# w_in begun on k tiles 0 to 3 with half of shift and scale; ring slots freed by halves; the last norm by halves on two engines

**Profile.** One profiled execution on the slowest core, in us unless ns is written; L12 is line 12 of the kernel. 1 busy time (PEld: TensorE's weight loads), 2 busy tenths in 40 slices (PEclk: granted clock), 3 DMA queues, 4 the chain that ended last, 5 costly groups with the idle time before them and its releaser, 6 DMA issues.

```text
span 1353.9 us, 20521 instructions
## 1 busy us (share of the span) xinstructions
PE 1235.1 (91%) x7543; PEld 537.6 (40%) x7544; DVE 359.5 (27%) x884; ACT 263.5 (19%) x623; POOL 27.1 (2%) x24
## 2 busy tenths in 40 slices
PE   4899999979999999988889998888899988889995
PEld 1677676643343334323223332232333322323431
DVE  2553777372211121111111121111121111111113
ACT  1444564241111111111111111111111111111111
POOL 0007000000000000000000000000000000000000
PEclk9899999979999999999999999999999999999998
DMA  8988635653999799999997999999799999997994
GB/s 329 349 320 295 218 125 188 247 162 125 396 409 410 284 395 410 409 410 409 410 410 292 410 409 410 409 410 409 317 382 410 410 410 410 410 410 288 410 409 173
DMA packets 138017, 470.42 MB, mean 347 GB/s; under 512 B 9021, under 2 KB 9610, under 8 KB 137866
## 3 DMA queue, kind: packets, MB, share of 16 engines
q1 hardware_dynamic: 137610, 468.93, 89.3%
q10 hardware_dynamic: 384, 1.18, 0.2%
HBM read 469.04 MB, written 1.05 MB: 347 GB/s over the span
## 4 chain that ended last, share of the span: by engine, by line
PE 48%; SPq 27%; DMA 20%; issue 3%; DVE 1%; ACT 1%; DVEq 0%; ACTq 0%
SPq L509 25%; PE ps L900 25%; DMA ring<-in_w_exp_dram 17%; PE pss L648 3%; PE pss L650 2%; PE pss L649 2%; PE pss L830 2%; PE ps L892 2%; PE pss L933 1%; PE ps L648 1%; PE pss L615 1%; DMA ring<-in_w_ada_dram 1%; PE ps L650 1%; PE ps L625 1%; PE ps L649 1%
## 5 line engine op out<-in xcount | busy, mean ns | idle before, releaser
L900 PE MATMUL ps<-ring,xe 128*64 128x512 f32 x2368 | 547.6, 599 | 43.7 <-DMA ring<-in_w_exp_dram 40.9
L900 PEld LDWEIGHTS ps<-ring,xe 128*64 128x64 f32 x2368 | 159.0, 136 | 360.3 <-issue 233.0
L900 PE MATMUL ps<-ring,aT 128*64 128x512 f32 x1184 | 274.0, 598 | 24.9 <-DMA ring<-in_w_exp_dram 24.5
L1805 DVE TENSOR_SCALAR zg<-ps 128x256 f32<-128x256 f32 x74 | 31.4, 425 | 487.6 <-PE ps L900 487.6
L900 PEld LDWEIGHTS ps<-ring,aT 128*64 128x64 f32 x1184 | 80.0, 136 | 185.5 <-issue 144.9
L1291 ACT ACTIVATE sg<-zg 128x256 f32<-128x256 f32 x74 | 30.9, 417 | 442.2 <-DVE zg L1805 442.2
L1833 DVE SCALAR_TENSOR_TENSOR ye_lo<-ps,wslot,ye_hi 128x512 fp32r<-128x512 f32 x37 | 27.8, 751 | 318.7 <-ACT ye_hi L1320 318.7
L1087 ACT ACTIVATE aT<-ps 128x256 f32<-128x256 f32 x74 | 28.4, 384 | 283.1 <-PE ps L924 283.1
L1421 DVE TENSOR_TENSOR p_lo<-ring,p_hi 128x1024 fp32r<-128x1024 f32 x52 | 65.2, 1259 | 57.5 <-ACT p_hi L1087 57.5
L648 PE MATMUL pss<-p_hi,hT_hi 128*128 128x512 f32 x144 | 59.2, 411 | 5.4 <-DVE p_lo L1421 5.4
L1087 ACT ACTIVATE p_hi<-ring 128x1024 fp32r<-128x1024 f32 x52 | 54.6, 1060 | 45.5 <-PE pss L650 30.8
(11 more groups left out here) (277 smaller groups left out, 867.4 us busy)
## 6 DMA issues: line engine op xcount, KB each, us to landing
ring<-in_w_exp_dram SPq DMA_DIRECT2D x384, 1024.0 KB, 18.2
ring<-in_w_in_dram SPq DMA_DIRECT2D x11, 2048.0 KB, 10.8
ring<-in_w_ada_dram SPq DMA_DIRECT2D x10, 2048.0 KB, 8.6
ring<-in_w_proj_a_dram SPq DMA_DIRECT2D x2, 2048.0 KB, 8.4
ring<-in_w_out_dram SPq DMA_DIRECT2D x2, 2048.0 KB, 7.6
gate_w<-in_w_ada_dram SPq DMA_DIRECT2D x2, 2048.0 KB, 10.7
ring<-in_w_proj_b_dram SPq DMA_DIRECT2D x1, 2048.0 KB, 7.5
x<-in_x_dram SPq DMA_DIRECT2D x2, 512.0 KB, 9.8
```

The lines of the kernel that those rows point to most:

```text
L900: last = nc.tensor.matmul(bank(b)[tile * SLOTS:(tile + 1) * SLOTS, :], lhs, rhs[:, cols + tile * COLS:cols + (tile + 1) * COLS], start=sta ...
L1805: nc.vector.tensor_scalar(zg[:, :], z[:, 0:COLS:2], LIMIT, None, ALU.min).then_inc(gate_ready, 1)
```

**Starting point.**

| what | value |
|---|---|
| time, median of 3 | 1358.49 us (1357.9 to 1358.81) |
| profiled execution: its own time, its span | 1356.42 us, 1353.9 us |
| TensorE matmul busy | 1235.1 us, 91% |
| VectorE, ScalarE busy | 359.5 us, 263.5 us |
| mean granted TensorE clock | 0.988 |
| TensorE's only listed waits from 45 to 235 us (for the copies of the gates, line 1165) | 3.5 us in 3 |
| rate of the loads over the span | 347 GB/s |

**Computes.**

```python
def reference(x, c, ...):                     # x: 1 x 256 x 1024, one layer, f32
    mod = silu(c) @ w_ada + b_ada             # w_ada: 1024 x 6144
    sh1, sc1, gt1, sh2, sc2, gt2 = split(mod, 6)
    h = rmsnorm(x, g_pre_mix) * (1 + sc1) + sh1
    z = h @ w_in                              # 1024 x 5632: q, k, v, pool input, two gates
    mixed = (gate_a * attention(q, k, v) @ w_proj_a + gate_b * pool(u) @ w_proj_b) @ w_out
    x = x + gt1 * rmsnorm(mixed, g_post_mix)
    h = rmsnorm(x, g_pre_ffn) * (1 + sc2) + sh2
    f = moe(h)                                # 32 experts, top 4, clamped SwiGLU; 12 MB of weights each
    return x + gt2 * rmsnorm(f, g_post_ffn)
```

**Patch.**

- The order of the first loads becomes adaLN chunks 0 and 2, the first chunk of w_in, then adaLN chunks 1 and 3. Chunks 0 and 2 hold shift and scale of columns 0 to 511, which are k tiles 0 to 3 of h.
- All loads of the ring are issued as two halves (k tiles 0 to 3, then 4 to 7), each with its own semaphore; for chunks that are split, each half waits for its own two quarters.
- TensorE makes rows 0 and 2, runs quarters 0 and 1 of w_in, makes rows 1 and 3, and goes on with quarter 2. The rotary angles and their sine move behind these.
- Gate chunks: TensorE waits for the copies tile by tile, with one product of probabilities and values moved ahead of that wait.
- The last norm works on halves of 512 columns, squares on ScalarE and the gain on VectorE at once on different banks; the root is ScalarE's with one correcting step.

```diff
+MOD_ORDER = [0, 2, 1, 3]
-CHUNKS = ([("ada", b) for b in ADA_COLS] + EARLY + [("in", b) for b in range(Z_EARLY, N_IN)]
+CHUNKS = ([("ada", b) for b in MOD_ORDER[:2]] + EARLY[:1] + [("ada", b) for b in MOD_ORDER[2:]] + EARLY[1:] + [("in", b) for b in range(Z_EARLY, N_IN)]
...
-                    sp.wait_ge(quarter_split, QUARTERS * (SPLIT.index(n) + 1))
+                    sp.wait_ge(quarter_split, QUARTERS * SPLIT.index(n) + 2 * (half + 1))
...
-                sp.dma_start(dst, source(kind, b)).then_inc(slot_loaded[slot_of(n)], 16)
+                src = source(kind, b)
+                for h in range(2):
+                    ks = slice(h * shape // 2, (h + 1) * shape // 2)
+                    if n >= NSLOT:
+                        wait_used(n - NSLOT, h)
+                    sp.dma_start(dst[:, ks, :], src[:, ks, :]).then_inc(slot_loaded[slot_of(n)][h], 16)
...
-            for n in range(len(ADA_COLS)):
-                wait_chunk(n)
-                modulation(n, n).then_inc(mod_done, 1)
-                if n == 1:
-                    for j in range(4):
-                        pe.wait_ge(xn_ready, NT)
-                        turn(xn, x_turned, j, 4 + j)
-                if n >= 1:
-                    first_columns(n - 1)
-            first_columns(len(ADA_COLS) - 1)
+            make_row(0)
+            for j in range(4):
+                pe.wait_ge(xn_ready, NT)
+                turn(xn, x_turned, j, 4 + j)
+            first_columns(0)
+            make_row(1)
+            first_columns(1)
...
             for c in range(Z_EARLY):
                 for quarter in range(QUARTERS):
+                    if c == 0 and quarter == 2:
+                        for j in (2, 3):
+                            make_row(j)
+                            first_columns(j)
...
+                chunk_ends = 0 < i < UNITS and i % QUARTERS == 0
+                if chunk_ends:
+                    values(i - 2)
                 if i < UNITS:
                     late_quarter(i)
...
+            for half in range(2):
+                modulation(half)
+                for j in range(2 * half, 2 * half + 2):
+                    modulate(x_turned, 0, hT_ready, range(2 * j, 2 * j + 2))
+                for j in range(2 * half, 2 * half + 2):
+                    split_rows(j)
+                    if j < Q_RING:
+                        split_rest(j)
+                if half == 0:
+                    make_angles()
...
             for tt in range(NT):
-                dve.wait_ge(y_squared, tt + 1)
-                step(nc.vector.tensor_tensor(y_sb[:, tt, :], ps_s[tt][:, :, :].rearrange("p a b -> p (a b)"),
-                                             gt[:, 1, :], ALU.mult))
-            inverse_rms(st[:, 6:6 + NT], D, EPS)
+                for i, half in enumerate((1, 0)):
+                    own = slice(half * COLS, (half + 1) * COLS)
+                    dve.wait_ge(tile_summed, tt + 1)
+                    if i:
+                        dve.wait_ge(y_squared, 2 * tt + 1)
+                    nc.vector.tensor_tensor(y_sb[:, tt, own], bank(2 * tt + half)[:, :], gt[:, 1, own], ALU.mult
+                                            ).then_inc(y_gained, 1)
```

More of the change, by code:

```diff
@@ L193, in block_kernel @@
         st = sb("st", [P, 16])
+        y_ss = sb("y_ss", [P, NT, 2])
+        y_root = sb("y_root", [P, NT])
         silu_rep = sb("silu_rep", [P, KD, P // TILES])
@@ L337, in block_kernel @@
         unit_loaded = [sem(f"unit{j}_loaded") for j in range(UPI)]
-        slot_loaded = [sem(f"slot{s}_loaded") for s in range(NSLOT)]
+        slot_loaded = [[sem(f"slot{s}_half{h}_loaded") for h in range(2)] for s in range(NSLOT)]
         rows_loaded = sem("rows_loaded")
@@ L465, in block_kernel @@
         stored = sem("stored")
+        y_gained = sem("y_gained")
+        y_mean = sem("y_mean")
+        y_rooted = sem("y_rooted")
         gate_loaded = sem("gate_loaded")
@@ L486, in source, with wait_used @@
                 return A["w_out"][0][:, b * COLS:(b + 1) * COLS].rearrange("(k p) n -> p k n", p=P)
-            def wait_used(n):
+            def wait_used(n, half=1):
                 kind, b = CHUNKS[n]
                 if n in SPLIT:
-                    sp.wait_ge(quarter_split, QUARTERS * (SPLIT.index(n) + 1))
+                    sp.wait_ge(quarter_split, QUARTERS * SPLIT.index(n) + 2 * (half + 1))
                 elif kind == "ada" and b in ADA_COLS:
-                    sp.wait_ge(mod_done, b + 1)
+                    sp.wait_ge(mod_done, MOD_ORDER.index(b) + 1)
                 elif kind == "ada":
@@ L522, in load @@
                 kind, b = CHUNKS[n]
-                if n >= NSLOT:
-                    wait_used(n - NSLOT)
                 shape = KD if kind != "pb" else NG
                 dst = ring[:, slot_of(n), :].rearrange("p (k n) -> p k n", k=shape)
-                sp.dma_start(dst, source(kind, b)).then_inc(slot_loaded[slot_of(n)], 16)
+                src = source(kind, b)
[4 more added lines that the diff above has]
+                    sp.dma_start(dst[:, ks, :], src[:, ks, :]).then_inc(slot_loaded[slot_of(n)][h], 16)
             load(0)
@@ L589, in _ @@
                     load_unit(e, j)
[L590 to L593, removed]
+            for i in range(2 * NT):
+                tt, half = i // 2, i % 2
+                own = slice(half * COLS, (half + 1) * COLS)
+                sp.wait_ge(y_ready, i + 1)
+                sp.dma_start(out[0, tt * P:(tt + 1) * P, own], y_sb[:, tt, own]).then_inc(stored, 16)
+            sp.wait_ge(stored, 16 * 2 * NT)
         @block.tensor
@@ L599, in chunk, with wait_chunk @@
                 return ring[:, slot_of(n), :].rearrange("p (k n) -> p k n", k=k)
-            def wait_chunk(n):
-                pe.wait_ge(slot_loaded[slot_of(n)], 16 * loads_up_to(n))
+            def wait_chunk(n, halves_of=(0, 1)):
+                for h in halves_of:
+                    pe.wait_ge(slot_loaded[slot_of(n)][h], 16 * loads_up_to(n))
             def turn(src, done, group, b):
@@ L622, in modulation @@
                 for turn_ in range(KD // TILES):
+                    if n is not None:
+                        wait_chunk(n, (turn_,))
                     for tile in range(TILES):
-                        k = tile * (KD // TILES) + turn_
+                        k = turn_ * TILES + tile
                         last = nc.tensor.matmul(bank(b)[tile * (P // TILES):(tile + 1) * (P // TILES), :],
@@ L637, in to_columns, with split_quarter @@
                 return last
-            def split_quarter(q, hi, lo, dst):
+            def split_quarter(q, hi, lo, dst, freed=None):
                 quarter = q % QUARTERS
@@ L643, in split_quarter @@
                 for tt in range(NT):
+                    if freed is not None:
+                        pe.wait_ge(gates_copied, freed + tt + 1)
                     rows_of = slice(tt * P, (tt + 1) * P)
@@ L657, in _, with make_row, first_columns @@
             pe.wait_ge(silu_ready, 1)
-            def first_columns(n):
-                pe.wait_ge(row_copied, n + 1)
-                to_columns(mrow[:, n % 2, :], 0, 4 * n).then_inc(row_spread, 1)
-            for n in range(len(ADA_COLS)):
-                wait_chunk(n)
-                modulation(n, n).then_inc(mod_done, 1)
-                if n == 1:
-                    for j in range(4):
-                        pe.wait_ge(xn_ready, NT)
-                        turn(xn, x_turned, j, 4 + j)
-                if n >= 1:
-                    first_columns(n - 1)
-            first_columns(len(ADA_COLS) - 1)
+            def make_row(j):
+                if j:
+                    pe.wait_ge(row_copied, j)
+                modulation(CHUNKS.index(("ada", MOD_ORDER[j])), 1).then_inc(mod_done, 1)
+            def first_columns(j):
+                pe.wait_ge(row_copied, j + 1)
+                to_columns(mrow[:, j % 2, :], 0, 4 * MOD_ORDER[j]).then_inc(row_spread, 1)
+            make_row(0)
[5 more added lines that the diff above has]
+            first_columns(1)
             def later(f):
                 n = CHUNKS.index(("ada", ADA_LATER[f]))
-                wait_chunk(n)
                 if f >= 2:
@@ L692, in _ @@
                         pe.wait_ge(z_copied, NT * (c - 1))
-                    split_quarter(QUARTERS * c + quarter, hT_hi, hT_lo, lambda tt: bank(2 * (c % 2) + tt))
+                    split_quarter(QUARTERS * c + quarter, hT_hi, hT_lo, lambda tt: bank(2 * ((c + 1) % 2) + tt))
                     before_ = AFTER.get(c - 1, [])
@@ L730, in late_quarter @@
             def late_quarter(i):
-                if i % QUARTERS == 0 and i:
-                    pe.wait_ge(gates_copied, NT * i // QUARTERS)
-                split_quarter(LATE_QUARTER + i, hT_hi, hT_lo, lambda tt: bank(6 + tt))
+                split_quarter(LATE_QUARTER + i, hT_hi, hT_lo, lambda tt: bank(6 + tt),
+                              NT * (i // QUARTERS - 1) if i % QUARTERS == 0 and i else None)
```

(99 more changed lines are left out.)

**After the run.** Run time went up by 0.94%.

| | before | after |
|---|---|---|
| median | 1357.9 us, 5 runs (1354.05 to 1358.81) | 1370.08 us, 5 runs (1366.94 to 1370.94) |
| ratio | | 1.0094, 95% interval 1.0079 to 1.0109 |
| span profiled | 1353.9 us | 1368.2 us |

The kernel became slower by 0.94%, some 12 us; 1362.7 us was forecast, with a range up to 1367.5. The following times from the traces, in us from the start of the span, show where the lag arises; a quarter is two k tiles of a chunk of w_in, counted through all chunks, so quarter 4 begins the second chunk and quarter 12 the fourth.

The account below looks back on a forecast made before the run. TensorE was taken to bound the stage from 41 to 235 us, passing w_in delays to the end one for one. Front +8, gates -2, end -1.8 gave +4.2, so 1362.7 us, range 1357.0 to 1367.5.

Parts of the forecast that it names:

- The path through TensorE: Front: TensorE hardly waits from 41 to 235 us, so a delay of w_in reaches the end one for one.
- the early start: First w_in matmul: starts at 34.4 us, 6.4 earlier, as only two adaLN rows precede it.
- two products, their columns, two row copies: Behind the two early quarters: products and columns take 5.8 us of TensorE, uncovered row copies 1.4.
- a second hollow: Before quarter 2: TensorE idle 4.4 us for modulation, four k tiles and split.
- The forecast start of w_in: Front: transposes from 21.8 us, second row and columns to about 30, same VectorE chain, w_in from 34.4 us.
- Quarter 2: First w_in chunk: 11.6 us inserted against 6.4 won, so it starts 5.2 us late.
- a side item: Behind the second hollow: the low clock is invited again, some 1.5 us a quarter.
- the queue's hold: Load queue behind the second half of w_in's first slot: about 15 us idle, costing perhaps 1.5 us at chunk 3.
- the two prices: Front: 6.7 us for late quarter 2 with the low clock, plus 1.5 for the queue, taken as +8.
- The savings: Attention gates and kernel end: about 2 us and about 1.8 us won back.
- Gates: Attention: three waits on gates, 3.5 us in the table, shrink by about 2 us.
- Last norm: Behind the last scatter: products spread over two engines and ScalarE's root save about 1.8 of 12 us.

**Why the prediction was wrong.**

**Outright.** The main cause is the new order of the front. TensorE does two quarters of w_in ahead of the last two adaLN rows, which makes its third quarter (two of the eight k tiles of a chunk) late (55.90 us instead of 47.89), and the load queue stands still until the fourth quarter is split (no byte from 45 to 54 us), so that the fourth chunk of w_in starts at 94.56 us instead of 77.04. With the old order of the front, but the loads by halves, the gates and the last norm as changed, the kernel took 1348.62 us where the kernel before took 1356.37, ratio 0.9949, against 1.0094 as changed: 20 us lie in that order and in the work on other engines that was put back with it. Its pooling stage, the first behind the first seven chunks of w_in, started at 136.03 us, against 137.99 in the kernel before and 157.32 as changed.

**The path through TensorE was right.** In what follows quarters are counted from 0 through all chunks of w_in, a hollow is an idle stretch of TensorE, and a lag is what the changed kernel is behind the kernel before. It was forecast that the early start would be paid for by two products, their columns, two row copies and a second hollow, that TensorE bounds the stage, and that a delay goes through to the end. This is in the trace, but for the stall for loads that is told below: TensorE makes the two rows and their columns from 44.14 to 51.46 us, 7.3 us where 7.2 were forecast, then comes a hollow of 4.45 us where 4.4 were, and of 19.3 us lost up to pooling 17.4 were still there at the first expert product, the rest won by the gates.

**The forecast start of w_in was too early by 2.3 us.** It was put at 34.4 us, 6.4 ahead of before; it was 36.73, 4.1 ahead. TensorE had been idle for 8.34 us before the transposes, and they and the row behind ran at the low clock: the transposes took 3.67 us instead of 1.97, the row 3.52 instead of 1.92. In the kernel before, a row's product of 3.34 us ran right ahead of the transposes and they ran at the high clock. This may be luck in part: with the old front put back a row's product stood ahead of them too, and they took 3.35 us in that profile. Quarter 2 was forecast 5.2 us late and was 8.0.

Keeping TensorE busy with products that nothing reads, ahead of the transposes and in both hollows, on top of a queue kept filled with loads whose destination is free, moved the pooling stage 7.5 us forward (149.25 to 141.76) and the kernel from 1.0047 to 0.999 of the time before; the clock was a third cause, and the forecast had it as a side item. Some 6 of the 7.5 us are the change's own, by estimate, as the kernel before has a slow quarter 0 too, 4.37 us. The Trainium skill, page "TensorE: Matmul & The Clock Gate", Part 1 (The HAM clock gate), says that the array's clock has two levels, set by how busy it has been, and that the same kernel shows different numbers of slow matmuls from run to run. The traces agree: in two kernels with the same instructions up to there, the second row took 1.93 us in one profile, with all rows made ahead of the quarters, and 3.52 in that of the changed kernel.

**The failed step: the queue's hold, priced at 1.5 us, cost 8 to 9.** The forecast saw that the queue would sit idle for about 15 us (it was about 16, from 43 to 59.26 us), and took the loads for nearly able to catch up, without adding up what stood behind the hold. That was 10.4 MB to the end of the fourth chunk: half a chunk, the third chunk, 3.4 MB of shared vectors, one adaLN chunk and the fourth chunk, 1 + 2 + 3.4 + 2 + 2. At the 388 GB/s of 80 to 100 us this is 28 us by estimate, with a chunk of 2,097,152 bytes; from 62 to 70 us, with the vectors behind the third chunk, the loads ran only at 218 to 267 GB/s. Quarter 12, the first of the fourth chunk, started 35 us behind the end of the hold in both kernels traced with it, and so at 94.56 us here. In the changed kernel that is 0.86, 1.65 and 4.15 us of waits, and then a quarter at the low clock for another 1.9. With shared vectors and the third chunk issued ahead of the waiting half the kernel came from 1.0094 to 1.0047 of the time before, and pooling 8.1 us forward. The Trainium skill, page "DMA: Bandwidth & Descriptors", section "Anatomy of one DMA", says that a DMA engine waits on no semaphore, the wait happens on the issuing sequencer before dispatch. The trace agrees: with the issues blocked from 38.7 to 59 us, the load engines moved 0 GB/s from 45 to 54 us.

**The limits stand side by side.** With the rows made ahead of the early quarters alone, quarter 4 started 1.1 us ahead of before, and the kernel was still at 1.0054, by the queue. With the queue filled alone it was at 1.0047, by TensorE. With both, in the best order of the loads that was tried, it was at 1.0001; with the clock kept up ahead of the transposes besides, at 0.9977, and the pooling stage started 0.4 us ahead of the kernel before. Adding the two prices as if they were apart was wrong too: the end of the hold depends on when quarter 3 is split, so late rows lengthen it.

**The savings were nearly right.** Gates: 2 us forecast, 1.9 measured, as the lag fell from 19.3 to 17.4 us. Last norm: 1.8 forecast, 2.0 measured behind the last scatter. Not forecast was a gain of the loads by halves: with the old front put back, w_in started 2.1 us earlier than in the kernel before, at 38.66 us.

**What stays open.** The experts took 1.1 us less in the profile after than in the one before (1037.1 and 1038.2 us), and between 1035.7 and 1039.5 us in the other profiles, with the same code. A part is the clock at the first expert, which took 9.5 us with the old front and 11.4 us in the kernel before; what sets the rest wasn't tried. How the 20 us split exactly between the late rows, the queue and the clock stays open: the parts depend on each other, and the clock was never raised in the changed kernel alone.

**What to carry to other kernels.**

Before work is pulled forward on a queue or an engine that runs in order, ask what then stands behind it: here two early quarters of w_in delayed the two rows that the other quarters needed, and a load that waits for a late event held back every load issued after it. Put loads whose destination is free ahead of a load that has to wait, and follow the queue's free slots to the point where they run dry. An idle stretch of some 4 us of TensorE is to be priced with the slow products behind it, which here cost 1.9 to 2.5 us, roughly half of the stretch again.

**What the runs showed of the hardware.**

A wait of 1.83 us for a half chunk was followed, about 1.5 us after TensorE had resumed, by some 3.5 us of matmuls 0.427 us apart instead of 0.227, in the run that filled the queue and made all rows first. A wait of 1.25 us in the run with the rows first alone was not. So it isn't only at the start of work, nor only behind long pauses, that the low level is seen.

With the filling, two matmuls of 512 columns were recorded for each f32 product with 32 columns of weights, 0.88 us for the pair at the full clock; the 8 meant to fill a hollow of 4.4 us took 7.05.
